# A hybrid attention and pooling layer on eight cores: another order of loads, first stages and end, and 32 of 64 weight blocks turned by TensorE

## What was changed

The first loads are issued in another order, and small ones move to ScalarE's queue or to a later place. Six tiles of x instead of eight are turned before the first pair; the second keys and values come into the list of groups. 32 of the 64 weight blocks (pairs 1 to 12, 13, 16, ... 58, and the last 4) are turned by six TensorE transposes into a bank of the ring and copied out by VectorE; the others stay with the DMA. Groups run at 1.6 a step, up to five halves of output products are kept for after the last pair, and the `pv` of the last eight pairs come closer together. For the last two tiles VectorE adds one half of x and GpSimd the other, and each half has a store of its own.

```diff
-    for e in range(6):
-        put(("xq", e), ("xr", e))
-        if e == 4:
-            put(("xt", 3), ("xs", 4), ("k", 0), ("v", 0))
-        else:
-            put(("xs", e))
-            if e:
-                put(("xt", e - 1))
-        if e < 2:
-            cast(1)
-        if e == 3:
-            put(("hk",))
-    cast(2)
-    put(("xt", 5), ("k", 1), ("v", 1))
-    cast(2)
-    put(("bias",))
-    put(("xq", 6), ("xr", 6), ("xs", 6), ("q", 0, 0), ("q", 0, 1), ("xq", 7), ("xr", 7), ("xs", 7), ("xt", 6), ("q", 0, 2), ("q", 0, 3))
-
-    pairs = [(b, c) for b in range(16) for c in range(4)]
-    todo = groups()
-    x_next, x_scale, x_turn = 8, [], [7]
+    def tile(e):
+        put(("xq", e), ("xr", e), ("xs", e))
+
+    tile(0)
+    tile(1)
+    put(("xt", 0))
+    tile(2)
+    put(("xt", 1), ("xq", 3), ("xr", 3))
+    cast(1)
+    put(("xs", 3), ("xt", 2))
+    cast(1)
+    put(("xt", 3), ("xq", 4), ("xr", 4), ("k", 0), ("xs", 4), ("v", 0), ("xt", 4))
+    cast(4)
+    put(("q", 0, 0), ("q", 0, 1))
+    tile(5)
+    put(("q", 0, 2), ("bias",), ("q", 0, 3), ("xt", 5))
+
+    pairs = ALL_PAIRS
+    todo = [("k", 1), ("v", 1)] + groups()
+    x_next, x_scale, x_turn = 6, [], []
...
-            return placed.get(("ot", s), mark) < mark and placed.get(("pp", s // 4, 3), mark) < mark
+            return placed.get(("ot", s), mark) < mark and placed.get(("pp", s // 4, 3), mark) < mark and (i >= len(pairs) or len(todo) > RESERVE + 2)
...
-    while i < len(pairs) + LAG or todo or stores or norms or sums:
+    for i, pair in enumerate(pairs):
         mark = len(order)
         fresh, sums = sums, []
-        pair = pairs[i] if i < len(pairs) else None
+        while not (any(("k", k) in placed for k in range(5) if keys_end(k) >= pair[0] + 3) and ("q", pair[0] // 4, 3) in placed):
+            assert group()
+            work -= 1
+        put(("qk",) + pair)
         put(*soon)
         soon.clear()
-        if pair:
-            put(("qk",) + pair)
-        if LAG <= i < len(pairs) + LAG:
-            put(("pv",) + pairs[i - LAG])
-        if 1 <= i < len(pairs) + 1:
-            put(("pt",) + pairs[i - 1])
-        if LAG <= i < len(pairs) + LAG and pairs[i - LAG][1] == 3:
-            put(("on", pairs[i - LAG][0]))
+        for p in pairs:
+            if PV_STEP[p] == i:
+                put(("pv",) + p)
+                if p[1] == 3:
+                    put(("on", p[0]))
+                    blocks.append(p[0])
+        if i:
+            put(("pt" if pairs[i - 1] in PE_TURNED else "dt",) + pairs[i - 1])
...
-        if jobs:
-            cast(2 if i < 2 else 1)
+        cast(CASTS[min(i, len(CASTS) - 1)])
...
+    last = [[("pv",) + pairs[-2]], [("pt",) + pairs[-1]], [("pv",) + pairs[-1], ("on", 15)], [("ot", 15)]]
+    while todo or sums or norms:
+        mark = len(order)
+        fresh, sums = sums, []
+        if last:
+            put(*last.pop(0))
+        put(*[("sr", t) for t in fresh])
+        if len(todo) > 2 or not last:
+            group()
+        finish(fresh)
     return order
+
+
+def keys_end(i):
+
+    return 4 * i + 2 if i else 4
...
-WORK = 1.5
-LAG = 4
+WORK = 1.6
 APART = (18, 2, 2, 2)
 AHEAD = 10
+CASTS = (0, 1, 1, 2, 1)
+RESERVE = 3
+
+
+
+NPT = 5
+ALL_PAIRS = [(b, c) for b in range(16) for c in range(4)]
+PE_TURNED = ALL_PAIRS[:12] + ALL_PAIRS[12:60:3] + ALL_PAIRS[-4:]
+PV_STEP = dict(zip(ALL_PAIRS, [i + 4 for i in range(56)] + [60, 60, 61, 62, 63, 63, 64, 64]))
...
+SHARED_RS = (14, 15)
...
         def store(t):
+            if t in SHARED_RS:
+                sp.wait_ge(sig["pool_res"], t + 1)
+                sp.dma_start(out=y_d[t * 128:(t + 1) * 128, 0:512], in_=os_[:, t % 2, 0:512]).then_inc(sig[f"os{t % 2}"], 16)
+                sp.wait_ge(sig["dve_res"], SHARED_RS.index(t) + 1)
+                sp.dma_start(out=y_d[t * 128:(t + 1) * 128, 512:1024], in_=os_[:, t % 2, 512:1024]).then_inc(sig[f"oh{t % 2}"], 16)
+                return
             sp.wait_ge(sig["pool_res"], t + 1)
             sp.dma_start(out=y_d[t * 128:(t + 1) * 128, :], in_=os_[:, t % 2, :]).then_inc(sig[f"os{t % 2}"], 16)
 
-        for i in range(NSLOT - 1):
+        for i in range(4):
             load(i)
-            if i < 2:
-                load_w_in(i, early[i], f"lw{i}")
+        for i in range(2):
+            load_w_in(i, early[i], f"lw{i}")
+        load(4)
         for i in range(2, EARLY):
             load_w_in(i, early[i], f"lw{i}")
-        load(NSLOT - 1)
-        sp.dma_start(out=sinkb[:], in_=bass.AP(sink_d.tensor, 0, [[0, 128], [1, 8]])).then_inc(sig["ld_small"], 16)
-        sp.dma_start(out=mrow1[:], in_=bass.AP(kmask_row_d.tensor, 0, [[0, 1], [EXT - 128, 2], [1, 128]])).then_inc(sig["ld_small"], 16)
-        sp.dma_start(out=mrow[:, 0, :], in_=bass.AP(kmask_row_d.tensor, 120, [[0, 128], [1, 24]])).then_inc(sig["ld_small"], 16)
-        sp.dma_start(out=mrow[:, 1, :], in_=bass.AP(kmask_row_d.tensor, 120 + 1536 + 504, [[0, 128], [1, 24]])).then_inc(sig["ld_small"], 16)
-        sp.dma_start(out=ps[:], in_=ps_d[:, :]).then_inc(sig["ld_small"], 16)
+        load(5)
+        sp.wait_ge(sig["scr"], 16)
+        sp.dma_start(out=B[:, 0:4, 0:384], in_=bass.AP(tab_scr.tensor, 0, [[1, 128], [512, 4], [1, 384]])).then_inc(sig["hank0"], 16)
+        sp.dma_start(out=B[:, 4:8, 1:385], in_=bass.AP(tab_scr.tensor, 4 * 512, [[1, 128], [512, 4], [1, 384]])).then_inc(sig["hank1"], 16)
         for tok in ORDER:
-            if tok[0] == "hk":
-                sp.wait_ge(sig["scr"], 16)
-                sp.dma_start(out=B[:, 0:4, 0:384], in_=bass.AP(tab_scr.tensor, 0, [[1, 128], [512, 4], [1, 384]])).then_inc(sig["hank0"], 16)
-                sp.dma_start(out=B[:, 4:8, 1:385], in_=bass.AP(tab_scr.tensor, 4 * 512, [[1, 128], [512, 4], [1, 384]])).then_inc(sig["hank1"], 16)
-            if tok[0] == "pt":
-                n = NTH[tok]
+            if tok[0] == "dt":
+                n = PAIR_NO[tok[1:]]
                 sp.wait_ge(sig["act_exp"], 2 * n)
-                if n > LAG + 1:
-                    sp.wait_ge(sig["pe_group"], GROUP[("pv",) + PAIRS[n - LAG - 2]])
-                sp.dma_start_transpose(out=PT[:, (n - 1) % (LAG + 1), :, :], in_=P[:, (n - 1) % 3, 32:800]
-                                       ).then_inc(sig[f"sp_pT{(n - 1) % (LAG + 1)}"], 16)
+                if n > NPT:
+                    sp.wait_ge(sig["pe_group"], GROUP[("pv",) + ALL_PAIRS[n - NPT - 1]])
+                sp.dma_start_transpose(out=PT[:, (n - 1) % NPT, :, :], in_=P[:, (n - 1) % 3, 32:800]).then_inc(sig[TURNED[n][0]], 16)
             if tok in LOAD_NO:
                 i = LOAD_NO[tok]
                 if i + NSLOT < len(LOADS):
...
                 if tok[0] == "rs":
                     store(tok[1])
                 if tok == ("cast", EARLY):
+                    sp.dma_start(out=mrow[:, 0, :], in_=bass.AP(kmask_row_d.tensor, 120, [[0, 128], [1, 24]])).then_inc(sig["ld_small"], 16)
+                    sp.dma_start(out=mrow[:, 1, :], in_=bass.AP(kmask_row_d.tensor, 120 + 1536 + 504, [[0, 128], [1, 24]])).then_inc(sig["ld_small"], 16)
+                    sp.dma_start(out=ps[:], in_=ps_d[:, :]).then_inc(sig["ld_small"], 16)
                     sp.dma_start(out=poolw_f, in_=poolw_d.rearrange("g c d -> c g d")).then_inc(sig["ld_late"], 16)
                 if tok == ("cast", NJOB - 1):
                     sp.dma_start(out=gpost[:], in_=bass.AP(gpost_d.tensor, 0, [[0, 128], [1, D]])).then_inc(sig["ld_post"], 16)
         sp.wait_ge(sig["os0"], 16 * 8)
         sp.wait_ge(sig["os1"], 16 * 8)
...
+            elif kind == "pt":
+                n = PAIR_NO[tok[1:]]
+                pe.wait_ge(sig["act_exp"], 2 * n)
+                wait_bank(tok)
+                for j in range(6):
+                    m = pe.transpose(out=bank_b(tok)[:, j, :], in_=P[:, (n - 1) % 3, 32 + j * 128:160 + j * 128], identity=ident[:])
+                m.then_inc(sig["pe_group"], 1)
...
-                pe.wait_ge(sig[f"sp_pT{(n - 1) % (LAG + 1)}"], turned(n))
+                pe.wait_ge(sig[TURNED[n][0]], TURNED[n][1])
                 if c == 0:
-                    pe.wait_ge(sig["act_v"], b // 4 + 2)
+                    pe.wait_ge(sig["act_v"], 1 + min(k for k in range(5) if keys_end(k) >= b + 3))
...
+        act.dma_start(out=gpre[:], in_=gpre_d[:, :]).then_inc(sig["ld_gpre"], 16)
         act.dma_start(out=relb[:], in_=relb_d[:, :]).then_inc(sig["ld_e"], 16)
         act.dma_start(out=ohs, in_=onehot_d[:, :]).then_inc(sig["ld_e"], 16)
-        act.dma_start(out=gpre[:], in_=gpre_d[:, :]).then_inc(sig["ld_gpre"], 16)
+        act.dma_start(out=sinkb[:], in_=bass.AP(sink_d.tensor, 0, [[0, 128], [1, 8]])).then_inc(sig["ld_sink"], 16)
+        act.dma_start(out=mrow1[:], in_=bass.AP(kmask_row_d.tensor, 0, [[0, 1], [EXT - 128, 2], [1, 128]])).then_inc(sig["ld_sink"], 16)
...
-                        act.wait_ge(sig[f"sp_pT{(n - 4) % (LAG + 1)}"], turned(n - 3))
+                        if ALL_PAIRS[n - 4] in PE_TURNED:
```

(103 more changed lines are left out.)

## The computation

```python
h = rmsnorm(x, pre_norm_g)                                  # (16384, 1024)
q, k, v, g_a, u_p, g_p = split(h @ w_in, [512, 640, 768, 1280, 1792])
# attention: 8 query heads of 64, 2 key heads, blocks of 128 queries over 384 keys
s = q_block @ k_window.T * 64**-0.5 + bias[rel]             # -1e30 outside |i-j| <= 128
m = max(max(s), sink)
p = exp(s - m) / (sum(exp(s - m)) + exp(sink - m))
a = (p @ v_window) * silu(g_a)
# pooling: four groups of 128 channels, windows 2, 4, 8, 16
y = window_mean(u_p) - u_p
b = (y @ pool_w[group]) * pool_scale * silu(g_p)
out = x + rmsnorm(concat(a, b) @ w_out, post_norm_g)
```

## Baseline

| | |
|---|---|
| time, median of 3 runs | 328.75 us (328.09 to 328.85) |
| the profiled execution | 330.38 us, span of its slowest core 329.3 us |
| spans of the eight cores | 320.3 to 329.3 us |
| granted TensorE clock, slowest core | 0.921 |
| busy of the span | TensorE 264.9 us (80%), ScalarE 174.7, VectorE 171.2, GpSimd 151.5 |
| share of the chain that ended last | TensorE 53%, waits for nothing recorded 11%, DMA 10%, GpSimd 10% |

### One profiled run, no edit

One profiled execution on the slowest core, in us unless ns is written; L12 is line 12 of the kernel. 1 busy time (PEld: TensorE's weight loads), 2 busy tenths in 40 slices (PEclk: granted clock), 3 DMA queues, 4 the chain that ended last, 5 costly groups with the idle time before them and its releaser, 6 DMA issues.

```text
span 329.3 us, 7154 instructions; the slowest of 8 cores (320.3 to 329.3 us)
## 1 busy us (share of the span) xinstructions
PE 264.9 (80%) x1874; PEld 134.4 (41%) x1874; DVE 171.2 (52%) x432; ACT 174.7 (53%) x453; POOL 151.5 (46%) x202
## 2 busy tenths in 40 slices
PE   0365594399998978998999989899997999994660
PEld 0134442135544432453667546564543444442220
DVE  0251105422557881768765666768674577963111
ACT  2524336437765652786666559476663556561110
POOL 1432323540389563675312667832164843337123
PEclk9999678559999995999999999999998899998777
DMA  6999923977699986299996646997919295944111
GB/s 153 306 316 291 245 107 82 315 219 152 137 238 233 282 196 150 43 211 218 234 174 81 166 82 159 187 293 101 190 22 184 48 201 125 119 121 151 66 64 64
DMA packets 67563, 55.38 MB, mean 168 GB/s; under 512 B 53274, under 2 KB 55836, under 8 KB 67524
## 3 DMA queue, kind: packets, MB, share of 16 engines
q1 hardware_dynamic: 67268, 54.83, 72.4%
q10 hardware_dynamic: 256, 0.09, 0.2%
HBM read 33.92 MB, written 8.40 MB: 129 GB/s over the span
## 4 chain that ended last, share of the span: by engine, by line
PE 53%; issue 11%; DMA 10%; POOL 10%; DVE 6%; ACT 6%; SPq 1%; DVEq 1%; POOLq 0%; ACTq 0%
PE ring L608 22%; PE ring L678 14%; DMA sb_slots<-x_ext 6%; PE sS L632 4%; DMA sb_PT<-sb_P 4%; PE ob L648 3%; PE ring L587 3%; PE ring L596 3%; POOL sb_os L977 3%; ACT sb_P L746 2%; DVE sb_os L847 2%; PE ring L577 2%; DVE sb_sc L809 2%; POOL sb_ta L945 1%; POOL sb_ta L953 1%
## 5 line engine op out<-in xcount | busy, mean ns | idle before, releaser
L608 PE MATMUL ring<-sb_hT,sb_Win_b 128*128 128x512 bf16 (+4 forms) x640 | 126.7, 349 | 7.0 <-DVE sb_hT L775 4.7
L746 ACT ACTIVATE sb_P<-sb_sc,sb_nm 128x385 bf16<-128x385 f32 x128 | 77.9, 609 | 63.8 <-DVE sb_nm L809 53.2
L809 DVE CUSTOM_DVE_ANT_0 sb_sc<-sS,sb_B 128x385 f32<-128x385 f32 x128 | 66.4, 555 | 41.0 <-PE sS L632 24.6
L608 PEld LDWEIGHTS ring<-sb_hT,sb_Win_b 128*128 128x128 bf16 x640 | 56.5, 100 | 56.4 <-issue 14.6
L678 PE MATMUL ring<-sb_Wout_b,sb_G 128*128 128x512 bf16 x256 | 66.3, 410 | 10.7 <-DVE sb_G L828 5.6
L977 POOL TENSOR_TENSOR sb_os<-sb_os,sb_slots 128x1024 f32<-128x1024 f32 x16 | 37.6, 2352 | 13.3 <-DVE sb_os L847 13.3
L678 PEld LDWEIGHTS ring<-sb_Wout_b,sb_G 128*128 128x128 bf16 x256 | 25.2, 104 | 41.6 <-issue 20.5
L847 DVE SCALAR_TENSOR_TENSOR sb_os<-ring,sb_rstd,sb_gpost 128x512 f32<-128x512 f32 x32 | 22.5, 745 | 24.7 <-POOL sb_rstd L884 20.9
L752 ACT ACTIVATE sb_junk<-ring 128x512 bf16<-128x512 f32 x32 | 18.8, 588 | 29.7 <-PE ring L678 29.7
L882 POOL TENSOR_SCALAR sb_r<-sb_ms 128x1 f32<-128x1 f32 x16 | 4.8, 300 | 58.6 <-ACT sb_junk L752 58.4
L945 POOL TENSOR_TENSOR sb_ta<-sb_upT 128x527 f32<-128x527 f32 x16 | 17.4, 1090 | 30.7 <-DVE sb_upT L790 13.4
(11 more groups left out here) (76 smaller groups left out, 281.7 us busy)
## 6 DMA issues: line engine op xcount, KB each, us to landing
sb_slots<-x_ext SPq DMA_DIRECT2D x34, 512.0 KB, 5.4
y<-sb_os SPq DMA_DIRECT2D x16, 512.0 KB, 5.2
sb_slots<-w_in SPq DMA_DIRECT2D x12, 512.0 KB, 7.3
sb_slots<-w_out SPq DMA_DIRECT2D x8, 512.0 KB, 5.0
sb_Wout_b<-w_in SPq DMA_DIRECT2D x4, 512.0 KB, 15.3
sb_B<-tab_scr SPq DMA_DIRECT2D x2, 768.0 KB, 17.7
sb_os<-w_in SPq DMA_DIRECT2D x2, 512.0 KB, 9.8
sb_PT<-sb_P SPq DMA_TRANSPOSE x64, 4.8
```

The lines of the kernel that those rows point to most:

```text
L608: m = pe.matmul(bank(tok)[:, off:off + m_], lhsT=Win_b[:, dk, wcol:wcol + 128], rhs=hT[:, dk, col:col + m_], start=(dk == 0), stop=(dk == 7))
L746: act.activation(out=P[:, (n - 1) % 3, 31 + 385 * g:416 + 385 * g], in_=sc[:, g, :], func=AF.Exp, bias=nm[:, g:g + 1], scale=-1.0, accum_o ...
L809: dve.tensor_tensor_reduce(out=sc[:, g, :], in0=sS[:, g, 0:385], in1=B[:, 4 * g + c, ::-1], scale=-1.0, scalar=3e38, op0=ALU.add, op1=ALU. ...
```

## On the chip

The kernel now needs 1.2% more time.

The changed kernel takes 333.69 us (median of 4 runs, 331.46 to 334.28) against 328.80 us (328.09 to 329.16); the ratio is 1.0124, 95% interval 1.0098 to 1.0151. By the ratio it is 4.1 us slower (the two medians lie 4.9 us apart), where 321 us was forecast. The profiled execution took 334.28 us.

What follows compares the result with a forecast made beforehand. TensorE was taken to bound the kernel between the two ends and to wait at the ends. The terms summed as 328.7 - 12.5 - 5 + 13 - 3, about 321 us, between 312 and 328.5.

Steps and rivals of the forecast that it cites:

- 28 turns cost 13 us: Where TensorE is busy: 28 of 32 turned blocks, six transposes taking 0.46 us each time, add 13 us; VectorE's copies cost little.
- The end wins 12.5 us net: After the last scores: about 19 us instead of 35.4 saves 16 us; two more halves run earlier, costing 3.5.
- The first stages win 5 us: Near 60 us: TensorE's waits of 3.36 and 4.68 us for x tiles go in part, 5 us off.
- Fewer turns by DMA win 3 us in the middle: Between 60 and 290 us: fewer DMA transposes remove a few late turns and late loads, 3 us off.
- The strongest way to end slower: Ring banks VectorE empties late: 28 turns hold TensorE 0.9 us each, adding 12 us, about 333 us; chance of slower 0.15.

## Looking back

### Why the prediction was wrong

The main cause of the measured 4.1 us is the turning of 28 weight blocks by TensorE in the stages that TensorE bounds. With these 28 back on the DMA, and the rest of the change in place, the kernel took 321.59 us, ratio 0.973: the rest gains 8.9 us, and the 28 turns take 13.0 us of it away (within about 2 us). The forecast of 321 us had four terms: 13 us lost by the turns, and won 12.5 us at the end, 5 us in the first stages and 3 us by fewer turns on the DMA. The cost of the turns and the end came out as forecast. What failed is the gain of the first stages and that of fewer turns on the DMA. The 3 us belong to the turns, so the turns were forecast at 10 us net and cost 13.0; the end and the first stages were forecast at 17.5 us together, and the rest of the change gained 8.9.

**28 turns cost 13 us: right in size, and only partly for the reason given.** The forecast was 0.46 us of TensorE's time for each turn and nothing else. At full clock a turn takes 0.34 us in the chain, 9.5 us for 28. With the clock as it was granted, TensorE was busy 11.3 us more on the median core than with the 28 on the DMA, 0.40 us a turn, and its span grew by 11.4 us. TensorE also waited in front of turns, for the softmax before them and for a bank of the ring, 6.1 us on the slowest core. But it waited less at other places, since its idle time on the median core is the same with these turns and without (59.4 against 59.6 us). With the transposes done twice the kernel took 5.5 us more, with the copy done twice 3.0 us more. The 16 turns in the middle cost 0.62 us each, the first 12 only 0.26 us; four of the 12 lie ahead of a wait of 8.38 us for the ninth tile of x. In the old order all 32 cost 7.0 us. The 13 turns from pair 21 to 61 cost 7.9 us in the new order and 3.9 in the old one. TensorE's work rose by 4.7 and 5.0 us; the difference is in its waits, which rose by about 3 us in the new order and fell by about 1 us in the old one. That the 0.46 us of the forecast is also the measured 13.0 us over 28 is in part luck, as a dear middle and a cheap beginning make it up.

**The end wins 12.5 us net: right.** From the last scores to the end the median core takes 21.1 instead of 35.4 us, 14.3 less, and one group of 1.73 us has moved ahead: 12.6 us. The forecast had saved 16 us and moved two, 3.5 us; both parts were about 1.7 us too large, so that the sum is so near is in part luck. The list of before had six halves of output products behind the last scores, the changed one has five; what went is mostly waiting. From the start of the scores of the last pair to the end TensorE was idle for 18.8 of 36.1 us, and now for 9.9 of 21.8 us, and the granted clock of this stretch rose from 0.77 to 0.94. No run has the new end alone; the 12.6 us are read from the traces.

**The first stages win 5 us: this failed.** With the first scores at 39.7 instead of 49.3 us the pairs do start 10 us earlier. But the large products wait for the ninth tile, whose products start at 67.16 instead of 64.32 us on the slowest cores (62.9 instead of 61.1 on the median): the waits of 3.36 and 4.68 us did not go, they became one of 8.38 us. The pairs ran ahead of the groups (the large products between them, 1.73 us each at full clock), and the lead is work put off. With 28 turns back on the DMA, pair 13 is 8.5 us ahead with three groups fewer done (5.2 us), so 3.3 us are won. From pair 13 to 21 that kernel takes 37.6 us instead of 33.0, with one group more (1.7 us): 2.9 us are lost. There the first output product waits 5.3 us for its weights, where it waited 3.6 us. Net the first stages won 0.4 us by pair 21 without the turns. With the turns in place, the changed kernel with the old first stages took 341.06 us, ratio 1.0340, 7.1 us more; of the 10.0 us that this is on the median core 3.3 us are there by pair 21, and the rest comes in later stages, whose order follows from the first. What the old first stages would do without the 28 turns was not run.

**Nothing was said of the stage between.** From pair 21 to the last scores the kernel with 28 turns back on the DMA takes 164.0 us, with 67 groups, where the kernel before takes 156.3 with 64 groups (three are 5.2 us): up to 2.5 us are lost. 1.7 us are waits of TensorE between the starts of pairs 61 and 64, where there were none; most is one wait of an output product for VectorE. So its median core wins 0.4 us in the first stages, loses 2.5 us here and wins 12.0 us at the end, 9.9 in all, and its span is 9.8 us shorter; by the ratio of the slowest cores it is 8.9 us.

**Fewer turns by DMA win 3 us in the middle: this failed outright.** Before, TensorE waited 2.1 us in all for blocks that the DMA turned, ScalarE 10.7 us; these waits lay mostly beside TensorE's work. The line of TensorE's waits before, and that of the kernel with 60 of the 64 blocks turned by the DMA in the new order (core 7):

```profile
PE ob L648 <- DMA sb_PT<-sb_P: 2.1, 2, 2.0
...
PE ob L692 <- DMA sb_PT<-sb_P: 0.4, 1, 0.4
```

In the new order TensorE had next to nothing left to win by taking blocks off the DMA (ScalarE still waited 12.1 us for them there). In the changed kernel the DMA's transposes land sooner:

```profile
sb_PT<-sb_P SPq DMA_TRANSPOSE x32, 3.8
```

3.8 us instead of 4.8, and nothing came of it: without any of the 28 on TensorE the stage from pair 21 to the last pair takes 164.0 us, with them 172.1 us. The engine that bounds the stage was given work that a queue with room had done at almost no cost.

**The strongest way to end slower** named turns that hold TensorE for 0.9 us each, 333 us in all. The time was 333.7 us, but not for that reason: the turns cost 0.46 us each on average, and the gains were missing. That the number is near is luck. Last, the forecast was made on the slowest core as if all moved together. The median span went from 325.9 to 327.5 us, the slowest from 329.3 to 333.2 us.

The Trainium skill has a rule for this choice: VectorE: DVE Perf Modes, in "Rules for kernel authors", says to turn a 128x128 block by TensorE where a result in PSUM will do, and by the DMA otherwise, and in "The three transpose paths" it gives 390 ns for one bf16 block by the one and 1309 ns by the other. The trace agrees that TensorE is the quicker path (six blocks in 0.34 us at full clock, against 3.8 us from issue to landing), but its six blocks, one behind the other, take less than the 390 ns of one, and here the measured figure decides. The time went the other way all the same, as the slower path was hidden and the quicker one was not.

### What to carry to other kernels

Price a move by the engine that receives the work, in the stage where it lands: 64 transfers that take 4.8 us each, and that TensorE waits for 2.1 us in all, are cheaper than 28 times 0.34 us or more on the engine that bounds the stage. Put such work on that engine only where its rows show a wait, here ahead of the ninth tile and after the last scores. When a stage starts earlier, compare the two kernels at the same milestone (here the scores of one pair), and count how much of the other work is done there, since a lead made by leaving work for later is paid back.

### What the runs showed of the hardware

With more transposes the granted clock of TensorE was higher in the profiled executions. The median core had 0.930 with the 32 turns put into the old order against 0.921 before, and 0.955 with each turn's six transposes done twice against 0.947 in the changed kernel. In the second comparison the difference lies between pairs 1 and 13 (0.87 against 0.83); from pair 21 to 61 both had 0.99 or more. Of 10.4 us of transposes added on the median core 1.7 us came back, as 512-column products of the output fell from a mean of 396 to 387 ns, and the span grew by 7.1 us. So this doubling understates the cost somewhat. At the end the clock moves more: both halves of the last output product took 5.08 us before, after waits of 4.47 and 0.89 us, and 3.61 us when the last stage was full; the clock of the last window was 0.80 and is 0.93.

A second copy of 0.55 us in each of 32 turns, on an engine busy for 34 of 50 us, cost 3.0 us and not 17.7. TensorE's waits for these copies, by the product with the values or by the next group in the same bank, rose from 1.3 to 2.9 us, and from the last scores to the end the median core took 22.5 instead of 21.1 us. The rest of VectorE's added work found room.
